# A streamed two-layer encoder on Trainium2: 20 ring slots handed on earlier, slots in twins, and four blocks in a transfer near the end

**Profile.** How to read it: one execution, slowest core, us unless ns; L and a number is a source line. 1 busy time by engine, 2 the same in 40 slices (tenths; PEclk the granted TensorE clock), 3 DMA queues, 4 the chain that set the end, 5 groups by cost and what they waited for, 6 DMA issues and landing times.

```text
span 1206.1 us, 22570 instructions; the slowest of 8 cores (1167.6 to 1206.1 us)
## 1 busy us (share of the span) xinstructions
PE 1144.9 (95%) x10790; PEld 403.8 (33%) x10790; DVE 309.5 (26%) x345; ACT 73.7 (6%) x155; POOL 12.4 (1%) x9
## 2 busy tenths in 40 slices
PE   6999999999999999999999999999999998877775
PEld 3544534334444433333333333333333332211211
DVE  2112301112346210100100008509239069400000
ACT  1000111121000000000101000000000001100000
POOL 0003000000000000000000000000000000000000
PEclk9999999999999999999999999999999999999999
DMA  8999899997999989999999999999999999999994
GB/s 364 425 425 425 347 429 426 398 420 288 418 427 425 404 328 426 429 426 426 427 427 425 427 427 427 426 429 426 425 428 426 427 428 428 425 428 428 427 428 196
DMA packets 36380, 494.16 MB, mean 410 GB/s; under 512 B 4160, under 2 KB 4416, under 8 KB 6208
## 3 DMA queue, kind: packets, MB, share of 16 engines
q1 hardware_dynamic: 34992, 486.29, 95.6%
q10 hardware_dynamic: 1296, 6.43, 1.3%
HBM read 491.66 MB, written 1.05 MB: 409 GB/s over the span
## 4 chain that ended last, share of the span: by engine, by line
PE 83%; DMA 16%; SPq 0%; ACT 0%; DVE 0%; issue 0%; ACTq 0%
PE ps L402 77%; DMA raw<-w_stream 16%; PE ps L436 4%; PE ps L509 1%; PE ps L471 0%; PE ps L455 0%; PE ps L481 0%; PE ps L496 0%; PE ps L497 0%; PE ps L482 0%; SPq L341 0%; ACT attn L987 0%; SPq L345 0%; ACT attn L993 0%; SPq L354 0%
## 5 line engine op out<-in xcount | busy, mean ns | idle before, releaser
L402 PE MATMUL ps<-raw,own 128*32 128x512 f32 x3488 | 382.7, 593 | 2.6 <-DMA raw<-w_stream 2.6
L402 PE MATMUL ps<-raw,work 128*32 128x512 f32 x1888 | 212.4, 600 | 32.5 <-DMA raw<-w_stream 32.5
L402 PEld LDWEIGHTS ps<-raw,own 128*32 128x32 f32 x3488 | 117.4, 110 | 252.0 <-issue 245.7
L402 PEld LDWEIGHTS ps<-raw,work 128*32 128x32 f32 x1888 | 67.5, 111 | 169.7 <-issue 129.8
L402 PE MATMUL ps<-attn,own 128*32 128x512 f32 x1072 | 119.8, 593 | 2.1 <-DMA attn<-w_stream 2.1
L402 PE MATMUL ps<-work,own 128*32 128x512 f32 x1072 | 119.8, 593 | 0.0
L402 PE MATMUL ps<-raw,attn 128*32 128x512 f32 x816 | 89.0, 592 | 0.0
L800 DVE TENSOR_TENSOR work<-attn,cols 128x1984 f32<-128x1984 f32 x32 | 71.2, 2226 | 1.1
L803 DVE TENSOR_REDUCE attn<-work 128x64 f32<-128x1984 f32 x32 | 71.0, 2220 | 1.1
L402 PEld LDWEIGHTS ps<-work,own 128*32 128x32 f32 x1072 | 38.0, 110 | 72.3 <-issue 72.2
L402 PEld LDWEIGHTS ps<-attn,own 128*32 128x32 f32 x1072 | 34.7, 110 | 82.2 <-issue 78.3
(11 more groups left out here) (130 smaller groups left out, 387.9 us busy)
## 6 DMA issues: line engine op xcount, KB each, us to landing
raw<-w_stream SPq DMA_DIRECT2D x146, 2048.0 KB, 22.0
attn<-w_stream SPq DMA_DIRECT2D x44, 2048.0 KB, 25.4
work<-w_stream SPq DMA_DIRECT2D x38, 2048.0 KB, 17.7
work<-x_t SPq DMA_DIRECT2D x7, 416.0 KB, 18.2
raw<-w_stream SPq DMA_DIRECT2D x2, 1024.0 KB, 6.5
attn<-w_stream SPq DMA_DIRECT2D x2, 1024.0 KB, 33.9
attn<-bias_in ACTq DMA_DIRECT2D x1, 1664.0 KB, 22.3
work<-rows_in ACTq DMA_DIRECT2D x1, 1536.0 KB, 13.5
```

What stands on the lines that cost most here:

```text
L402: mm = nc.tensor.matmul(ps[TG * s:TG * s + TG, bank + i, :], stationary(j, s, g), block_of(c, STRIP * s, STRIP), start=j == 0 and onto is ...
```

**Timings so far.**

| what | us |
|---|---|
| median of 3 executions | 1209.2 (1207.27 to 1210.88) |
| the profiled execution's own time | 1207.95 |
| its span on the slowest core (6) | 1206.1 |
| TensorE (PE) busy | 1144.9, 95% |
| VectorE busy | 309.5, 26% |
| ScalarE busy | 73.7, 6% |
| moved by DMA | 494.16 MB, mean 410 GB/s |

**Reference program.**

```
z = rms_norm(h, norm_g[0]) @ w_in_ab[0]
q, k, v, gate_a, u_b, gate_b = jnp.split(z, AB_SPLITS, axis=-1)
y_a = window_attention(q, k, v, rel_bias, attn_sinks[0]) * silu(gate_a)
y_b = multiscale_pool(u_b, w_pool[0], pool_scale[0]) * silu(gate_b)
h = h + jnp.concatenate([y_a, y_b], axis=-1) @ w_out_ab[0]

z = rms_norm(h, norm_g[1]) @ w_in_c[0]
val, glu_gate, gate_c = jnp.split(z, 3, axis=-1)
y_c = conformer_conv(val, glu_gate, dw_w[0], dw_b[0], ln_g[0], ln_b[0]) * silu(gate_c)
h = h + y_c @ w_out_c[0]
return rms_norm(h, final_norm_g)[:, N_META:]
```

**Patch.** The diff, cut to its core:

```diff
+RESIDUAL_FROM = place("out0", 0, 22)
+TWINS = ((0, 1), (2, 3), (PAIRS + 1, PAIRS + 2))
+TWINS_FROM = end("out0", 1) + 12
+FOURS_FROM = place("gc", 1, 16)
+FOURS_TO = CHUNKS - 12
...
         [(ATTENDED, CHUNKS)],
-        [(end("kv", 0), end("pool", 0))],
-        [(end("kv", 0), POOL_FROM), (end("pool", 0), end("gc", 0))]]
+        [(end("kv", 0), RESIDUAL_FROM)],
+        [(end("kv", 0), POOL_FROM), (end("u", 0), end("gc", 0))]]
...
-        pair = min(open_, key=lambda p: (open_[p], p))
-        pairs = (pair,)
+        units = [(p,) for p in open_]
+        if TWINS_FROM <= c < FOURS_TO:
+            units = list(TWINS) + [u for u in units if not any(u[0] in twin for twin in TWINS)]
+        pairs = min(units, key=lambda u: (max(open_[p] for p in u), u))
         n = ROW * len(pairs)
-        after[c] = max(open_[p] for p in pairs)
         slot.update({c + i: ROW * pairs[0] + i for i in range(n)})
-        out.extend([(c, 1), (c + 1, 1)] if c in (0, CHUNKS - 2) else [(c, n)])
+        if n == ROW or FOURS_FROM <= c:
+            after[c] = max(open_[p] for p in pairs)
+            out.extend([(c, 1), (c + 1, 1)] if c in (0, CHUNKS - 2) else [(c, n)])
+        else:
+            after.update({c + ROW * i: open_[p] for i, p in enumerate(pairs)})
+            out.extend((c + ROW * i, ROW) for i in range(len(pairs)))
+        for i, p in enumerate(pairs):
+            free[p] = c + (n if FOURS_FROM <= c else ROW * (i + 1))
...
+        d = own_store[:, 0:GROUPS * STRIP].rearrange("p (g c) -> p g c", g=GROUPS)
+        dT = own_store[:, GROUPS * STRIP:2 * GROUPS * STRIP].rearrange("p (g b c) -> p g b c", g=GROUPS, b=4)
...
-        d = work(GROUPS * STRIP).rearrange("p (g c) -> p g c", g=GROUPS)
-        dT = work(GROUPS * STRIP).rearrange("p (g b c) -> p g b c", g=GROUPS, b=4)
...
-                act.wait_ge(chunks_used, end("pool", 0))
+                act.wait_ge(chunks_used, RESIDUAL_FROM)
                 act.dma_start(h.rearrange("p g n c -> p (g n c)"), rows_in).then_inc(h_in, 16)
```

More of the change, by code:

```diff
@@ L120, in loads @@
                  for p, spans in enumerate(room) if any(c + ROW <= b for _, b in spans)}
-        pair = min(open_, key=lambda p: (open_[p], p))
-        pairs = (pair,)
+        units = [(p,) for p in open_]
+        if TWINS_FROM <= c < FOURS_TO:
+            units = list(TWINS) + [u for u in units if not any(u[0] in twin for twin in TWINS)]
+        pairs = min(units, key=lambda u: (max(open_[p] for p in u), u))
         n = ROW * len(pairs)
-        after[c] = max(open_[p] for p in pairs)
         slot.update({c + i: ROW * pairs[0] + i for i in range(n)})
-        out.extend([(c, 1), (c + 1, 1)] if c in (0, CHUNKS - 2) else [(c, n)])
+        if n == ROW or FOURS_FROM <= c:
[6 more added lines that the diff above has]
+            free[p] = c + (n if FOURS_FROM <= c else ROW * (i + 1))
         c += n
-        for p in pairs:
-            free[p] = c
     return out, slot, after
```

**Estimate beforehand.** The weight stream was taken to set the end, with 7.12 us of TensorE behind it. Own time 1207.95 - 2.0 (sum at block 220) + 0 = 1205.95, plus 1.25 to the median: 1207.2 us, range 1202.8 to 1211.0.

**Outcome.** New time over old: 0.9966, so close to no change.

The changed kernel takes **1205.09 us** (median of 9 executions, 1203.56 to 1205.41) against 1209.11 of the kernel before (9 executions, 1207.27 to 1211.09, measured beside it). The ratio is 0.9966, with a 95% interval of 0.9957 to 0.9975: 4.1 us less, 3.0 to 5.2. Its 0.34% is just past the 0.3% that I had called no change (the interval is 0.25 to 0.43%). All ratios here compare undisturbed executions only; the listed medians of e2, e5, e8 and e9 each include one execution that the chip's slower state lengthened.

A forecast was written before the change was run, and what follows sets the result against it.

The forecast's parts named there:

- The stall removed: Weight stream at 420 to 450 us: block 154 goes out right behind 152, the queue doesn't run dry; -7.1 us.
- its two heirs: New idle times of the stream: +4.9 us at block 178, +3.6 us at most at block 220.
- the mean-rate way: Difference at block 220 as the sum of idle times: -7.1, -0.5, +4.9 and +3.6, together +0.9 us.
- The sum at block 220: Block 220's landing difference is the end's: +0.9 by mean rate, -3.5 or -2.3 by landing (cores 6, 0); -2.0 taken.
- The fours: Thirteen transfers replace 26 in the stream's last part: nothing left to save, 0, between -1.3 and +1.3 us.
- The gaps of TensorE: With the fours TensorE works 7.3 us and idles 2.5 us, thirteen times; unbroken up to at least 1000 us.
- The rival with the clock: TensorE's clock falls behind the fours' gaps and TensorE becomes the bound again: 1213.7 us if just crossing; chance 0.06.
- the 9.8 us of my bound: TensorE in the fours: until clock drops lengthen four blocks beyond 9.8 us, nothing is lost.
- The sign that I had named for a price: TensorE's runs of four blocks exceeding 9 us would show that the clock has a price.
- The residual: Its load, issued at 482.6, is there by about 500, before its reader at 508.45: cost 0.
- The gain stays: Rival: block 220 not late, 1202.1 us, or landings right on the slowest core and fours 1% faster, 1204.4; chance 0.23.
- Each merged transfer saves its fixed part: Rival: 2.3 us not hidden in each issue, 13 issues gone, 30 us less: 1177 us; chance 0.01.

The follow-up runs named there:

- e2: Kernel before plus only the order by twins and the fours, slots and residual as before: 1208.97 us, ratio 0.9999.
- e5: Changed kernel with twins only from block 244 and fours up to the end, no single blocks there: 1209.69 us, ratio 1.0009 to the kernel before.
- e8: e1 with block 220 held until 210 blocks are used in place of 204: 1212.96 us, ratio 1.0031 to the kernel before.
- e9: Changed kernel with twins only from block 240 and 30 fours in place of 13: 1202.65 us, ratio 0.9944 to the kernel before.
- e3: Changed kernel with each four issued as two transfers of two: 1205.77 us, ratio 0.9971 to the kernel before.
- e1: Only the memory part of the change on the kernel before, no twins and no fours: 1203.64 us, ratio 0.9956.
- e11: Kernel before with its slots, plus fours and the order by twins only from block 244: 1207.16 us, ratio 0.9981.

**Why the prediction was right in its path and 2 us off in its size.**

*The stall removed, and its two heirs.* Right: all three at the places and times named. By mean rate I had -7.6 + 4.9 + 3.6; measured -7.1, +3.9 and +2.3. Both heirs were smaller than forecast, so the mean-rate way comes to -0.9 instead of +0.9, and for the change as a whole it is out: the end moved by 4.1.

*The sum at block 220: mis-sized, and the choice between its two ways only half settled.* By landing the change is worth 603.5 - 601.4 = 2.1 us on core 0 and 604.9 - 601.4 = 3.5 us on core 6. I took 2.0, because part of core 6's lag would even out. It didn't: core 6's last piece went from 1190.10 to 1185.72, 4.4 us, those of cores 0, 2 and 4 from 1188.8 to 1189.0 to 1185.7, 3.2 us. Without fours the executions as a whole are 3.5 us shorter (e3, 2.2 to 4.8), which is the landing on the slowest core, -3.5, not my -2.0. This term is where most of the miss lies. That the time still fell inside the range is owed to the bound of -3.5, not to the -2.0 chosen inside it. The landing isn't the whole rule either: from e1 to e3 the end moved 1.8 us, the transferred volume at 590 to 600 says (409 - 322)/427 x 10 = 2.0, while the landing (9.7 to 10.1 behind the issue, against 7.2 to 7.4 behind one 3.4 us later) moves by only 0.5 to 1 us on three of the cores. There, and from e1 to e8, the mean rate is the better guide. The runs don't give a formula for when which holds.

*The fours: term 0, measured -0.6 (e3 to the change), within my bound of 1.3.* The transfer rate in 1040 to 1180 us is 427 to 428 GB/s on the four cores in place of 427, and 428 to 429 in e11: 0.2 to 0.5% of 140 us, 0.3 to 0.7 us. That nothing is left to save between transfers was not quite right: one packet of 32 KB takes 1216 ns (median, core 2), two of 16 KB 2 x 614, which is 1%, or 1.3 us in 52 blocks: 0.1 us for each four, the size that the early cores show. Only e11, with 2.3 us, goes beyond the bound. The Trainium skill (SBUF — State Buffer, The DMA setup-cost knee), weighed in the prediction, has about 2 us of fixed cost in each transfer, and the estimate from it was 26 us for thirteen transfers saved; e11 and e3 show a tenth of that at most. The fixed part is real for one transfer in an empty queue (7.2 to 7.8 us, of which 4.9 are the data), and hidden in a stream that never empties.

*The gaps of TensorE: wrong in form.* Forecast were thirteen gaps of 2.5 us, and none before 1000 us. The second holds: TensorE is busy for 400.00 of 400 us up to 1000, and the first gap ends at 1008.90. But there are fewer long ones, up to 6.8 us, and short ones between them. The rival with the clock had its mechanism right and its price wrong. Core 6 of the changed kernel, around a gap of 6.55 us that ends at 1068.31:

```profile
1067.00:1071.00 4.00, 2.69 (x16) 0.73 (x20) 0.00 (x0) 0.00 (x0) 0.00 (x0) 0.50 0.91 393
1071.00:1075.00 4.00, 4.00 (x28) 0.90 (x24) 0.00 (x0) 0.00 (x0) 0.00 (x0) 0.61 1.08 467
1075.00:1079.00 4.00, 4.00 (x44) 1.07 (x40) 0.00 (x0) 0.00 (x0) 0.00 (x0) 1.00 1.01 434
```

The granted clock is 0.50 and 0.61 of 2.4 GHz, that is 1.2 GHz for most of 8 us, and four blocks took 9.95 us:

```profile
1068.31 9.95 PE L420 MATMUL ps<-attn,work 128*32 128x512 f32 x64 [6.55 <-DMA attn<-w_stream]
1078.08 7.04 PE L420 MATMUL ps<-raw,work 128*32 128x512 f32 x64
1088.39 11.88 PE L420 MATMUL ps<-raw,work 128*32 128x512 f32 x96 [3.27 <-DMA raw<-w_stream]
```

That is over the 9.8 us of my bound, and the next piece starts without a wait; but the piece behind it waits 3.27 us again, so the delay is gone within 20 us. The long gaps are followed by pieces with slack. The sign that I had named for a price, four blocks in over 9 us, came, and the price did not: core 6 starts its last piece at 1185.72, the others at 1185.71 to 1185.75. It costs nothing as long as the end comes in twos; e5 shows the price where it doesn't. (The blocks that come as before are the last ten, not twelve: the four of block 446 reaches to 449.)

*The residual: cost 0.* It landed 12.6 us and the gain 18.3 us behind their issue at 482.4, so by 501, and its reader starts at 508.3. No run speaks against it.

*The rivals.* "The gain stays" was written with two ends, 1202.1 and 1204.4, the latter as "the landings right on the slowest core and the fours 1% faster". What came is close to this one: it had the better reading, and I gave it the smaller chance. Its first end, the full 7.1 us, didn't come: the two heirs are there. "Each merged transfer saves its fixed part" (1177) is refuted by e3 and e11.

*What stays open.* The memory alone gives 5.3 us, where the landing (9.7 to 10.1 us behind an issue at an unchanged count, against 12.9 to 14.1) gives 3 to 4. I can't say where the other 1 to 2 us are from; the intervals reach down to 3.7, and the early cores 0, 2 and 4 say 4.6. That the instructions' own fetches push the engines apart, as the prediction supposed, was not tested; their 84 packets and 0.5% are unchanged. And that fours give 2.3 us in e11 and 0.6 elsewhere is likely scatter, as the early cores give 1.2 there.

**What to carry to other kernels.**

In this kernel, bound by its weight stream, only idle time of the queue counts, and when each transfer goes out can be read from the counts and TensorE's times to within 0.2 us; what an idle moment costs at the end could not, to better than 2 us. Work out next where the saved lead runs out, since part of a gain is lost again at the next place where the queue is short. An order that waits for a partner (twins) belongs where the queue is deep, which the lead alone doesn't tell: the same rule cost 1 to 2 us at block 216, with 10 to 14 us from issue to landing, and nothing that showed behind block 240, with 27. Larger transfers are worth little in a full queue, here some 0.1 us for each two merged, and at the very end they cost, for nothing starts before the whole has landed and TensorE meets its last work at the low clock. And before two runs that differ by 1 or 2 us are compared, look at how each core starts.

**What the runs showed that I had not expected.**

- Slack ahead of an issue isn't the waiting time in the queue but that less the 7.2 us an empty queue needs; and with the share at 0.97 to 0.98 some of the 16 engines are already idle (e2: a hold of 3.4 us ahead of a landing that took 13.0 us cost 1 to 2 us). This is how I read it; no run varies the hold in a full queue.
- A granted clock of 0.79 in place of 1.00 from 17 to 25 us, in TensorE's first matmuls, is still there 1180 us later as 1.7 us in the span of that core (e1: 1201.9 and 1201.7 against 1200.4 and 1200.1). By the spans it strikes one core or more in most executions, and it fits this that the profiled execution of the kernel before, with no core late, stands 1.25 us below the median of the runs.
- Behind the gaps of 2.3 and of 4.2 to 6.8 us in TensorE's work shown above, four blocks took 8.45 to 9.95 us instead of 7.07, behind one of 2.67 us six blocks 12.20 instead of 10.51; behind one of 1.26 us nothing was lost. Where the clock was read behind such a gap, it was at 1.2 GHz for a few us.
